# Last quad of a mixture-of-experts decoder: coarser weight pieces and more filler products

**Profile.** How to read it: one execution, slowest core, us unless ns; L and a number is a source line. 1 busy time by engine, 2 the same in 40 slices (tenths; PEclk the granted TensorE clock), 3 DMA queues, 4 the chain that set the end, 5 groups by cost and what they waited for, 6 DMA issues and landing times.

```text
span 1163.8 us, 12340 instructions
## 1 busy us (share of the span) xinstructions
PE 823.4 (71%) x5238; PEld 403.2 (35%) x5238; DVE 276.2 (24%) x504; ACT 140.6 (12%) x328; POOL 24.0 (2%) x27
## 2 busy tenths in 40 slices
PE   9999999672727282818689999959191919190966
PEld 8965655130303030303234565613030303030322
DVE  3565673010101010101038746401010101010102
ACT  2011211010101010101012241101010101010100
POOL 1000110000000000000002100000000000000000
PEclk9999999895959595959789999989595959596989
DMA  9995398999999999999999818899999999999997
GB/s 351 274 330 214 152 389 344 429 432 425 435 423 430 429 433 427 433 425 426 416 416 405 346 71 344 336 429 432 427 431 427 435 424 432 427 433 427 425 419 286
DMA packets 46344, 447.74 MB, mean 385 GB/s; under 512 B 3632, under 2 KB 5976, under 8 KB 26072
## 3 DMA queue, kind: packets, MB, share of 16 engines
q1 hardware_dynamic: 44224, 444.42, 91.4%
q10 hardware_dynamic: 2072, 2.62, 1.2%
HBM read 444.41 MB, written 2.62 MB: 384 GB/s over the span
## 4 chain that ended last, share of the span: by engine, by line
PE 45%; DMA 43%; SPq 9%; issue 1%; DVE 1%; ACT 1%; POOL 0%; DVEq 0%; POOLq 0%
PE ps L1386 44%; DMA ring<-in_moe_w_in 40%; SPq L461 5%; SPq L378 4%; DMA spare<-in_moe_w_out 3%; PE ps L1389 1%; DMA xs<-in_x 0%; ACT ps L665 0%; DVE work L1133 0%; DVE ring L1265 0%; ACT work L661 0%; POOL rstd L518 0%; ACT work L608 0%; DVEq L65 0%; ACT work L753 0%
## 5 line engine op out<-in xcount | busy, mean ns | idle before, releaser
L1386 PE MATMUL ps<-ring,work 128*32 128x512 f32 (+1 forms) x2464 | 440.3, 651 | 298.3 <-DMA ring<-in_moe_w_in 286.8
L1386 PEld LDWEIGHTS ps<-ring,work 128*32 128x32 f32 (+1 forms) x2464 | 149.1, 132 | 564.6 <-issue 560.4
L1386 PE MATMUL ps<-work 128*32 128x512 f32 (+3 forms) x1170 | 214.1, 534 | 18.9 <-DVE work L1216 9.8
L1208 DVE SCALAR_TENSOR_TENSOR work<-work,ps 128x512 f32<-128x512 f32 x16 | 17.3, 1081 | 635.4 <-ACT work L691 635.4
L1386 PEld LDWEIGHTS ps<-work 128*32 128x32 f32 (+2 forms) x1170 | 88.5, 139 | 135.7 <-issue 111.3
L1386 PE MATMUL ps<-spare,work 128*32 128x512 f32 x256 | 117.1, 608 | 0.0
L691 ACT ACTIVATE work<-ps 128x512 f32<-128x512 f32 x16 | 17.5, 1097 | 539.3 <-PE ps L1386 539.3
L1386 PEld LDWEIGHTS ps<-work,xs 128*128 128x128 f32 x512 | 58.8, 192 | 15.1 <-issue 15.1
L1386 PE MATMUL ps<-work,xs 128*128 128x128 f32 x512 | 62.8, 279 | 0.0
L1386 PE MATMUL ps<-work,ring 128*128 128x128 f32 (+1 forms) x352 | 53.3, 313 | 0.3 <-DVE work L809 0.3
L1386 PEld LDWEIGHTS ps<-work,ring 128*128 128x128 f32 x352 | 49.3, 191 | 4.5 <-issue 0.6
(11 more groups left out here) (155 smaller groups left out, 353.2 us busy)
## 6 DMA issues: line engine op xcount, KB each, us to landing
ring<-in_moe_w_in SPq DMA_DIRECT2D x38, 4096.0 KB, 30.6
ring<-in_moe_w_in SPq DMA_DIRECT2D x44, 2048.0 KB, 14.2
work<-in_moe_w_out SPq DMA_DIRECT2D x42, 2048.0 KB, 34.8
spare<-in_moe_w_out SPq DMA_DIRECT2D x14, 2048.0 KB, 46.2
ring<-in_moe_w_in SPq DMA_DIRECT2D x16, 1024.0 KB, 30.3
ring<-in_hg_w_in SPq DMA_DIRECT2D x7, 2048.0 KB, 22.7
work<-in_moe_w_out SPq DMA_DIRECT2D x21, 512.0 KB, 17.6
ring<-in_w_kv SPq DMA_DIRECT2D x3, 2048.0 KB, 26.8
```

The lines of the kernel that those rows point to most:

```text
L1208: dve.scalar_tensor_tensor(hid_rows, hid_rows, 1.0, in_hidden(6), ALU.add, ALU.mult).then_inc(silu_ready, 1)
L1386: return pe.matmul(o, l, r, start=start, stop=stop)
```

**Timings so far.**

- time, median of 3 runs: 1163.95 us (1163.62 to 1163.96)
- time of the profiled execution: 1165.64 us
- span of the profiled execution: 1163.8 us
- TensorE busy with matmuls (PE): 823.4 us, 71%
- VectorE busy (DVE): 276.2 us, 24%
- ScalarE busy (ACT): 140.6 us, 12%
- chain that ended last: PE 45%, DMA 43%, SyncE's queue 9%
- queue of the weights (q1): 444.42 MB, 91.4% of 16 engines' span
- mean granted TensorE clock: 0.865 of full

**Task.**

```python
def expert_block(args):          # xb: a block of token rows of one expert e
    xb, e = args
    hu = xb @ w_in[e]            # (.., 1024) @ (1024, 1024): gate and up matrices side by side
    return (jax.nn.silu(hu[:, :EXPERT_FF]) * hu[:, EXPERT_FF:]) @ w_out[e]   # EXPERT_FF = 512
...
y = y_buf[dest] * flat_w[order][:, None]
out = jnp.zeros_like(ht).at[token_of].add(y)
# for each layer:
#   x = x + mixer(rms_norm(x)); x = x + hier_moe(rms_norm(x)); after layer 0 also the shared keys and values
```

**Modification.** In the last quad of both layers the third and last quarter of the up matrices become one piece, 16 KB for each partition like the first half; row blocks 0 and 1 of the down matrices become one piece of 8 KB for each partition. Filler products now stand behind each half of the up matrices, and also behind down row blocks 0 and 1 and behind row block 2.

```diff
-ROW_PARTS = (1 + GRP, 2 + GRP)
+ROW_PARTS = (1 + GRP, 2)
+LAST_DOWN = (slice(0, 2), slice(2, 3), slice(3, 4))
...
                 def load_last_up():
-                    for part, ks in enumerate(((0, 4), (4, 6), (6, 8))):
-                        if part == 1:
+                    for part, ks in enumerate(((0, 4), (4, 8))):
+                        if part:
                             sp.wait_ge(up_done, 2 * (P0 + QUADS - 1))
                         for x in range(GRP):
-                            load_pair(E - GRP + x, x, loaded[2 * x] if part == 2 else row_part_in[part], ks)
+                            load_pair(E - GRP + x, x, loaded[2 * x] if part else row_part_in[0], ks)
                 def load_last_down():
                     sp.wait_ge(down_done, 2 * (P0 + QUADS - 1))
-                    parts = [(k, slice(0, D)) for k in range(KF)]
+                    parts = [(k, slice(0, D)) for k in LAST_DOWN]
                     if layer:
-                        parts[KF - 1:] = [(KF - 1, slice(0, 512)), (KF - 1, slice(512, D))]
-                    for i, (k, cs) in enumerate(parts):
+                        parts[-1:] = [(LAST_DOWN[-1], slice(0, 512)), (LAST_DOWN[-1], slice(512, D))]
+                    for i, (ks, cs) in enumerate(parts):
                         for x in range(GRP):
-                            sp.dma_start(down_view(down_home[x])[:, k:k + 1, cs],
-                                         down_rows(moe_w_out[layer, E - GRP + x])[:, k:k + 1, cs])\
-                              .then_inc(down_in[x] if i == KF else down_part_in[i], 16)
+                            sp.dma_start(down_view(down_home[x])[:, ks, cs],
+                                         down_rows(moe_w_out[layer, E - GRP + x])[:, ks, cs])\
+                              .then_inc(down_in[x] if i == len(LAST_DOWN) else down_part_in[i], 16)
...
                             if last:
-                                for part, ks in enumerate((range(0, 4), range(4, 6), range(6, 8))):
-                                    if part < 2:
-                                        pe.wait_ge(row_part_in[part], 16 * ROW_PARTS[part] * (layer + 1))
+                                for part, ks in enumerate((range(0, 4), range(4, 8))):
+                                    if part == 0:
+                                        pe.wait_ge(row_part_in[0], 16 * ROW_PARTS[0] * (layer + 1))
                                     else:
                                         pairs_in()
                                     for gate_up in range(2):
                                         if part == 0:
                                             pe.wait_ge(y_ready, it * (2 * UN) + (2 * q - 1 + gate_up))
                                         i = up(gate_up, ks)
-                                        if part == 2:
+                                        if part:
                                             i.then_inc(up_done, 1)
                                     if part == 0:
                                         i.then_inc(rows_done, 1)
-                                    if part:
-                                        keep_busy(12, 5)
+                                    keep_busy(12, 5)
...
-                        for k in range(KF - 1):
-                            pe.wait_ge(down_part_in[k], 16 * GRP * (layer + 1))
+                        for i, ks in enumerate(LAST_DOWN[:-1]):
+                            pe.wait_ge(down_part_in[i], 16 * GRP * (layer + 1))
                             for half in range(2):
-                                down(layer, down_home, half, [k])
-                        pe.wait_ge(down_part_in[KF - 1], 16 * GRP * (layer + 1))
+                                down(layer, down_home, half, range(KF)[ks])
+                            keep_busy(12, 5)
+                        pe.wait_ge(down_part_in[len(LAST_DOWN) - 1], 16 * GRP * (layer + 1))
                         down(layer, down_home, 0, [KF - 1]).then_inc(down_done, 1)
```

More of the change, by code:

```diff
@@ L194, in build @@
         row_part_in = [sem(f"row_part{i}_in") for i in range(2)]
-        down_part_in = [sem(f"last_down_part{k}_in") for k in range(KF)]
+        down_part_in = [sem(f"last_down_part{k}_in") for k in range(len(LAST_DOWN))]
         count_done = sem("counts_done")
```

**Predicted.** Where the change acts, the kernel was taken to wait for weights, with TensorE behind its data once the down product begins. +5 us in layer 1 and about +1 us net from layer 0 gave 1169.8 us, range 1167.0 to 1172.2.

**Outcome.** Run time went up by 0.69%.

| | before | after |
|---|---|---|
| time, median | 1163.88 us (4 runs, 1163.62 to 1163.96) | 1171.62 us (4 runs, 1170.97 to 1172.35) |
| ratio to before | | 1.0069, 95% interval 1.0057 to 1.0082 |
| time and span of the profiled execution | 1165.64 and 1163.8 us | 1171.24 and 1169.4 us |

A forecast was written before the change was run, and what follows sets the result against it.

The forecast's parts named there:

- slow start: Layer 1, second up half: 64 matmuls behind over 7 us of idle take 9.2 us, as seen behind 5.1 us.
- the down product was to begin near 1148: Layer 1: hidden transposes and copies still need 4.1 us behind the up half, so the down product begins near 1148.
- every filler burst was to delay real work: Layer 1 down row blocks: each 2.9 us burst delays work; first half of the last block ends near 1160, not 1154.5.
- some tenths off: Layer 1: pipelining and slightly earlier landings of larger pieces save some tenths of a us, leaving +5 us.
- Layer 0 was to lose about 1 us net: Layer 0: last block at about 602 instead of 598.1, then full clock instead of half; net about +1 us.
- The passing on: Layer 1's mixer, led by TensorE, passes on layer 0's net loss of about 1 us.
- The strongest way to the other side: Extra fillers hold the clock: up halves 7.1 us, layer 0 gains 1.6, layer 1 loses only 2.7; time 1165.1 us.
- The mechanism: Last quads: 64 instead of 32 matmuls wait for the late landing; TensorE falls behind and fillers delay work.
- The terms: The two layers' losses: +5 us in layer 1 and about +1 us net in layer 0.
- The credit for layer 0: Layer 0's last block and the products behind it run at full clock, groups 0.63 instead of 1.07 us; net about +1 us.
- the loss in layer 1: Last quad of layer 1: +5 us, and nothing behind it gives that back.

The follow-up runs named there:

- the first trace of the kernel before: The kernel before with nothing changed, in the first of its three traced executions: 1165.64 us.

**Why the prediction was right, and 1.8 us short.**

The main cause of the 7.7 us is the filler products behind the down row blocks, on a TensorE that the coarse up half had put behind its data. With those fillers taken out of both layers and all else left as changed, the kernel took 1162.14 us: 9.5 us below the changed kernel and 1.6 us below the kernel before (ratio 0.9988, 0.9978 to 0.9998). With the up pieces of before and the same fillers behind the down blocks, it took 1166.25 us, so there the down part cost 2.5 us. Neither the coarse pieces nor the fillers make the 7.7 us by themselves. How far TensorE falls behind hangs on its clock: with 40 filler products instead of 12 ahead of the second up half, which then ran at the full clock, the kernel took 1167.74 us, 3.9 us less. No run had the coarse up half without the coarse down piece, so these two are not told apart.

The prediction was 1169.8 us, in the range 1167.0 to 1172.2; the time was 1171.62. Point by point:

- The up half as one piece was to leave 64 matmuls behind the landing with a slow start, 9.2 us, and the down product was to begin near 1148. It took 8.41 us in layer 1 and 9.38 in layer 0, and the down product began at 1147.87. That this start came out so near is in part luck: the half landed 0.5 us later than in the trace of before (1135.36 against 1134.86), and took 0.8 us less than forecast. That the start would be slow was argued from a row of the kernel before, in which 64 products behind 5.1 us of idle took 9.2 us; that it is the clock was then shown by 40 filler products instead of 12 ahead of that half: both halves took 7.07 us and the kernel 1167.74 us. The Trainium skill, TensorE: Matmul & The Clock Gate, section HAM oscillation — how this bites in real kernels, describes the same loss, a wait for data that sends each next burst of matmuls off at the half clock; the trace agrees, with 8.41 us behind a 7.07 us wait against 7.07 us behind one of 0.96.
- From there every filler burst was to delay real work, and the first half of the last row block was to end near 1160. Its two groups of four products started at 1159.05 and 1159.50 and took 0.6 us each: right. Pipelining and earlier landings of larger pieces were to take some tenths off; what was saved is mainly the 0.8 us of the up half, and from the start of layer 1's mixer to the landing of its last up piece the changed kernel took 527.3 us against 527.5 to 527.6 before. With the fillers of layer 1 alone taken out, the kernel took 1166.14 us, 5.5 us less.
- Layer 0 was to lose about 1 us net, and the mixer of layer 1 was to pass it on. The passing on is right: from the mixer's first products out of newly loaded weights to the landing of the last up piece of layer 1 it is 527.2 to 527.6 us in eight traces (three of the kernel before, one each of the changed one and its four variants), whatever layer 0 did. The size is wrong: 1.8 us against the two traces of the kernel before that lie at its median, and the down fillers of layer 0 alone cost 4.0 us in the time.
- The strongest way to the other side was that the extra fillers hold the clock over the up halves, for 1165.1 us. The 12 products behind the first half did not: 7.07 and 7.80 us of wait were left. With 40 of them the clock did hold and both second halves took 7.07 us, yet the time was 1167.74 us, so this way was also 2.6 us too cheap.

The mechanism held; the step that failed is the baseline of the sum. The terms were taken against the one trace of the kernel before, whose execution took 1165.64 us, and then added to the median of 1163.95. In that execution the last waits of both layers were followed by the half clock (in layer 0 the last row block at 1.07 us for a group of four products and the products behind it, 3.06 us for four against 1.98; in layer 1 row block 2 at 1.07 us a group against 0.63), so its ends were 0.9 and 0.6 us later than in the two at the median, of 1163.98 and 1163.88 us. The credit for layer 0, where the last block and the products behind it would run at the full clock instead of the half, was thereby too large, and the loss in layer 1 too small: 1.8 instead of 1 us, 5.7 instead of 5. Put on that execution's own span instead of the median, the same terms, 5.9 us in all, give 1163.8 + 5.9 = 1169.7 us of span, against 1169.4 measured.

That the coarse pieces alone come out 1.6 us ahead is read from traces as the same clock: without fillers TensorE reaches the last block of layer 0 with 1.05 us of wait instead of 3.2, its groups of four products take 0.63 us at the most instead of 1.07, and the mixer begins at 604.57 instead of 606.31. Nearest to a test, with the up pieces of before and the down fillers, the last block of layer 0 also ran at 0.63 us a group and the mixer began at 605.41. No run held the clock alone with the pieces of before, so this part is argued, not shown.

**What to carry to other kernels.**

A filler product is free only while a wait stands behind it: before adding one, look whether the wait that it is to fill survives the rest of the change, since on an engine that runs in order it is otherwise plain work. Coarser pieces move work behind a later landing, and so can use up the very waits that the fillers were meant for; each half of such a change should be timed by itself. And before a difference read from one trace is added to a median, see whether that trace's own time lies at the median.

**What the runs showed of the hardware.**

The clock behind a wait is not the same from execution to execution: behind a wait of about 3.5 us for the last up quarter in layer 1, the same 32 products took 3.64 us in one trace of the kernel before (granted clock 1.00) and 5.34 us in the other two (0.68). In layer 0, behind 3.2 us of wait, the last row block ran at 1.07 us for a group of four products from its first group in two traces (granted clock 0.50 and 0.51), and in the third began with one at 0.63 before the clock fell (0.61 over the block). The Trainium skill, TensorE: Matmul & The Clock Gate, section What's actually happening, says of the start of a kernel that the number of matmuls that run slow varies from run to run; these traces show the like in the middle of one, with the 3.64 and 5.34 us above.

One might expect a stretch of 527 us that waits mostly for loads to take up a delay at its start. The one from layer 1's mixer to the landing of its last up piece took up none of a delay of 3 us: it kept to 527.2 to 527.6 us in all eight traces. A reading of why, argued and not tested: it begins with the mixer, and there, in the first trace of the kernel before, TensorE is busy for all of 80 us with the DMA engines at 0.69 of theirs (columns: window, its length, busy time and instructions of PE, PEld, DVE, ACT and POOL, granted clock, share of the DMA engines, GB/s):

```profile
610.00:690.00 80.00, 80.00 (x231) 39.78 (x231) 60.77 (x108) 25.33 (x68) 10.52 (x6) 1.00 0.69 279
```

So the work on TensorE sets the pace there and not the stream, and all that follows would shift as a whole.
